# Interleaved order of the input projection's weight chunks, sums of squares from the transposed x, another ring of weight slots

### Which function is being tuned?

```python
h = RMSNorm(x)                                  # x: 512 tokens x 2048
z = h @ W_in + b_in                             # 2048 x 8192: q 1024, k 512, v 512, u 1024, ug 1024, gates 4096
a = softmax(rope(norm(q)) rope(norm(k))^T / sqrt(128)) v @ W_attn_o     # 8 heads, 4 key/value heads
c = silu(LN(depthwise_conv31(u * sigmoid(ug)))) @ W_conv_o
x = x + (sigmoid(g_a) * a + sigmoid(g_c) * c) @ W_out
gt, val = split(RMSNorm(x) @ W_up)              # 2048 x 11264
x = x + (silu(dwconv3(gt)) * val) @ W_down      # 5632 x 2048
y = RMSNorm_final(x)
```

### What was edited?

The 64 chunks of `W_in` come in another order: four groups of (4 of gated units, 1 of keys), two of (4 of queries, 1 of values), two of (4 of gates, 1 of values), then the other six groups of gates. x_all (4.2 MB) and the local rows of x (0.8 MB) are no longer loaded for the sums of squares: ScalarE squares the transposed x, GpSimd adds the 16 squares one by one into `x_acc`, TensorE sums over partitions with `mean_w`. For the local rows TensorE sums all 16 squares. `kv_low`, which overwrites `kv_x`, waits for the square. The bias of the values is added to the attention's output per partition instead of to the values. The places of convolution, softmax, norms and evacuations move, and so do PSUM banks and SBUF regions. The ring has 5 + 3 slots at first (before: 7, with 5 more once the keys and values were done), 8 more from the end of the values on, and 4 near the end of the stage.

```diff
+def plan_order():
+    order = []
+    for n in range(DQ):
+        order += [("glu", n, q) for q in range(DQ)] + [("k", 0, n)]
+    for n in range(2):
+        order += [("q", n, q) for q in range(DQ)] + [("v", 0, n)]
+    for n in range(N_GATE):
+        order += [("gate", n, q) for q in range(DQ)]
+        if n < 2:
+            order.append(("v", 0, 2 + n))
+    return order
...
-N_RING = 7
-N_KV = 5
-N_ATT = 2
-N_MIX = 2
+N_RING = 5
...
-SCORES_AT = 29
+SCORES_AT = 38
...
-LN_MEAN_AT = 48
-LN_VAR_AT = LN_MEAN_AT + 2
-LN_SPREAD_AT = LN_VAR_AT + 2
-CONV_AT = (17, 34)
+GLU_DVE_AT = (6, 11, 16, 20)
+CONV_AT = (16, 25)
+K_DVE_AT = 22
+TURN_K_AT = 31
+Q_DVE_AT = 30
+TURN_Q_AT = 36
+V_STORE_AT = 41
+LN_MEAN_AT = 44
+LN_VAR_AT = 49
+LN_SPREAD_AT = 53
+SILU_AT = 58
...
+def plan_slots():
+    V = [C_OF["v", 0, q] for q in range(DQ)]
+    return ([(-1, N_CHUNKS)] * N_RING
+            + [(-1, 21)] * 2
+            + [(-1, 9)]
+            + [(V[q], N_CHUNKS) for q in range(DQ)] * 2
+            + [(MIX_C - 2, N_CHUNKS)] * 2
+            + [(OUT_C - 1, N_CHUNKS), (OUT_C + 3, N_CHUNKS)])
...
@@ SyncE
-            for q in range(DQ):
-                if q > 0:
-                    load_xt(q)
-                load(K_C + q, w_in[K_G, q])
-                if q in (1, 2):
-                    load_tok(q - 1)
...
+            for c, (kind, n, q) in enumerate(ORDER):
+                group = {"glu": GLU_GROUPS[n % DQ], "k": K_G, "v": V_G, "q": Q_G + n, "gate": GATE_G + n}[kind]
+                load(c, w_in[group, q])
+                if kind == "glu" and q == 2:
+                    load_xt(n)
...
@@ GpSimd
+            for k in range(1, KD):
+                pool.wait_ge(x_squared, k + 1)
+                if k > 1:
+                    pool.wait_ge(x_accumulated, k - 1)
+                first = x_sq[:, 0, :] if k == 1 else x_acc[:, :]
+                pool.tensor_tensor(x_acc[:, :], first, x_sq[:, k % 2, :], ALU.add).then_inc(x_accumulated, 1)
+            pool.wait_ge(meansq_ready, 2)
             root(x_rstd[:, 0:TT], x_ms[:, 0:TT]).then_inc(rstd_ready, 1)
...
@@ ScalarE
-            def squares(t):
-                rows = P if t < TT else LOC
-                act.wait_ge(xtok_loaded[t], 16)
-                act.activation(x_tok[0:rows, t % 2, :], x_tok[0:rows, t % 2, :], ACT.Square,
-                               accum_out=x_ss[0:rows, t:t + 1]).then_inc(squares_summed, 1)
...
+            def x_squares(n):
+                for k in range(KQ * n, KQ * n + KQ):
+                    if k == 2:
+                        act.wait_ge(x_accumulated, 1)
+                    elif k > 2:
+                        act.wait_ge(x_accumulated, k - 1)
+                    act.activation(x_sq[:, k % 2, :], kv_x[:, k, :], ACT.Square).then_inc(x_squared, 1)
...
+            for i, (kind, n, q) in enumerate(ORDER):
+                if kind == "k":
+                    kv_highs(q)
+                split(i)
...
+                if kind == "k":
+                    x_squares(q)
...
@@ VectorE
             def kv_low_of(k):
                 dve.wait_ge(kv_high_ready, k + 1)
+                dve.wait_ge(x_squared, k + 1)
...
+            for i, (kind, n, q) in enumerate(ORDER):
+                if kind == "k":
+                    for k in range(KQ * q, KQ * q + KQ):
+                        kv_low_of(k)
+                split(i)
...
@@ TensorE
-            for q in range(DQ):
-                kv_chunk(K_C + q, 0, q)
-            for q in range(DQ):
-                kv_chunk(V_C + q, 4, q)
...
+            for i, (kind, n, q) in enumerate(ORDER):
+                if i == 0:
+                    pe.wait_ge(loc_low_ready, KQ)
+                if kind == "glu":
+                    if n == 3 and q == 0:
+                        pe.wait_ge(meansq_ready, 1)
+                    three(i, bank[4 + n][0:LOC, :], KQ * q, loc_high, loc_low, q == 0, q == DQ - 1)
+                elif kind == "k":
+                    kv_chunk(i, q)
+                elif kind == "v":
                     if q == 0:
-                        pe.wait_ge(*((k_evacuated, n + 1) if c < Q_C else (glu_evacuated, n - 3)))
-                    three(c, bank[n % 2][0:LOC, :], KQ * q, loc_high, loc_low, q == 0, q == DQ - 1)
+                        pe.wait_ge(k_evacuated, TT)
+                    kv_chunk(i, q)
+                elif kind == "q":
+                    if q == 0:
+                        pe.wait_ge(*((meansq_ready, 2) if n == 0 else (glu_evacuated, 4)))
+                    three(i, bank[6 + n][0:MIX, :], KQ * q, mix_high, mix_low, q == 0, q == DQ - 1)
...
             def turn_q(b):
                 pe.wait_ge(q_roped, 1)
-                pe.wait_ge(v_evacuated, TT)
+                pe.wait_ge(kt_stored, KV_HEADS)
```

More of the change, by code:

```diff
@@ L66 @@
 N_GATE = 2 * D // WIDE
[L69 to L75, removed]
+GLU_GROUPS = (U_G, UG_G, U_G + 1, UG_G + 1)
+def plan_order():
[9 more added lines that the diff above has]
+    return order
+ORDER = plan_order()
+C_OF = {what: c for c, what in enumerate(ORDER)}
+MIX_C = len(ORDER)
 OUT_C = MIX_C + 4 * 4
@@ L145, in round_at @@
     return None
+def plan_slots():
[6 more added lines that the diff above has]
+            + [(OUT_C - 1, N_CHUNKS), (OUT_C + 3, N_CHUNKS)])
+GATE_SLOT = N_RING
+PROD_SLOT = GATE_SLOT + 2
+KV_SLOT = PROD_SLOT + 1
+V_SLOT = KV_SLOT + 2 * DQ
+K_SLOT = V_SLOT + 2
+X_SLOT = K_SLOT + 1
 def plan_ring():
     slots, before, turn = [], [], []
-    holds, turns = {N_RING + s: V_C + s % DQ for s in range(N_KV)}, {}
+    free_after = [free for free, _ in plan_slots()]
+    last_chunk = [last for _, last in plan_slots()]
+    turns = [0] * len(free_after)
+    first = [True] * len(free_after)
     for c in range(N_CHUNKS):
[L154 to L161, removed]
+        slot = min((s for s in range(len(free_after)) if c <= last_chunk[s]), key=lambda s: free_after[s])
         slots.append(slot)
-        before.append(holds.get(slot))
-        holds[slot] = c
-        turns[slot] = turns.get(slot, 0) + (c not in PIECED)
+        before.append(None if first[slot] else free_after[slot])
+        first[slot] = False
+        free_after[slot] = c
+        turns[slot] += c not in PIECED
         turn.append(turns[slot])
@@ L171 @@
 RING_SLOT, RING_BEFORE, RING_TURN = plan_ring()
+PROD_FREE = max(c for c in range(MIX_C) if RING_SLOT[c] == PROD_SLOT) + 1
+assert RING_SLOT[FIN_C] not in RING_SLOT[FIN_C + 1:]
 def pieces_done(c, kk=KQ - 1):
@@ L215, in build @@
         assert cursor[0] <= nc.sbuf_top, (cursor[0], nc.sbuf_top)
-        slot_at = ([r_ring + s * CHUNK * 4 for s in range(N_RING)] + [r_kv + s * CHUNK * 4 for s in range(N_KV)]
-                   + [r_v, r_kt, r_k, r_x + 8 * KB, r_x + 8 * KB, r_cn])
+        slot_at = ([r_ring + s * CHUNK * 4 for s in range(N_RING)] + [r_gates, r_gates + 8 * KB, r_v]
+                   + [r_kv + s * CHUNK * 4 for s in range(2 * DQ)] + [r_v, r_kt, r_k, r_x + 8 * KB])
         w_raw = [at(f"w_raw{s}", [CHUNK], F32, o) for s, o in enumerate(slot_at)]
@@ L347, in build @@
         xt_loaded = [sem(f"xt_loaded{n}") for n in range(DQ)]
-        xt_head_loaded = [sem(f"xt_head_loaded{k}") for k in range(KQ)]
-        xtok_loaded = [sem(f"xtok_loaded{t}") for t in range(TT + 1)]
-        xtloc_loaded = sem("xtloc_loaded")
+        xtloc_loaded = [sem(f"xtloc_loaded{n}") for n in range(KQ)]
         gain_loaded = sem("gain_loaded")
@@ L573, in _ @@
             pool.wait_ge(gain_loaded, 16)
[L574 to L577, removed]
-            pool.wait_ge(meansq_ready, 1)
+            for n in range(KQ):
+                k = slice(KQ * n, KQ * n + KQ)
+                pool.wait_ge(xtloc_loaded[n], 16)
+                pool.tensor_tensor(loc_xg[:, k, :], loc_x[:, k, :],
+                                   col("g_mix", KQ * n, KQ).unsqueeze(2).to_broadcast([P, KQ, LOC]),
+                                   ALU.mult).then_inc(loc_scaled, 1)
+            pool.wait_ge(meansq_ready, 1)
+            root(x_rstd[0:LOC, TT:TT + 1], x_ms[0:LOC, TT:TT + 1]).then_inc(rstd_ready, 1)
+            for k in range(1, KD):
[5 more added lines that the diff above has]
+            pool.wait_ge(meansq_ready, 2)
             root(x_rstd[:, 0:TT], x_ms[:, 0:TT]).then_inc(rstd_ready, 1)
[L580 to L583, removed]
             pool.wait_ge(attn_par_loaded, 16 * 5)
@@ L751, in kv_highs, with loc_squares @@
+            def loc_squares():
+                for n in range(KQ):
+                    k = slice(KQ * n, KQ * n + KQ)
+                    act.wait_ge(xtloc_loaded[n], 16)
+                    act.activation(loc_sq[:, k, :], loc_x[:, k, :], ACT.Square).then_inc(loc_squared, 1)
             def kv_highs(n):
+                act.wait_ge(xt_loaded[n], 16)
                 for k in range(KQ * n, KQ * n + KQ):
-                    kv_high_of(k)
-            def squares(t):
-                rows = P if t < TT else LOC
-                act.wait_ge(xtok_loaded[t], 16)
```

(186 more changed lines are left out.)

260 lines of the change are left out of this document (113 added, 147 removed).

### Where does the old version spend its time?

One profiled execution on the slowest core, in us unless ns is written; L12 is line 12 of the kernel. 1 busy time (PEld: TensorE's weight loads), 2 busy tenths in 40 slices (PEclk: granted clock), 3 DMA queues, 4 the chain that ended last, 5 costly groups with the idle time before them and its releaser, 6 DMA issues.

```text
span 843.0 us, 7823 instructions; the slowest of 8 cores (819.9 to 843.0 us)
## 1 busy us (share of the span) xinstructions
PE 727.2 (86%) x3022; PEld 483.1 (57%) x3022; DVE 642.4 (76%) x419; ACT 522.9 (62%) x449; POOL 247.5 (29%) x140
## 2 busy tenths in 40 slices
PE   6689999996697699899999899897797977878865
PEld 4568887654354467455565556564564645556453
DVE  2434518789789987789899789696797967978776
ACT  3354216753464476767688768476685766767575
POOL 0002770007600102323333552340514415043242
PEclk9778888888999899899999999899999999999998
DMA  8969948996497388999999999999999999999992
GB/s 240 306 227 314 354 183 256 333 349 227 156 341 252 110 292 283 313 353 344 345 330 338 349 343 327 342 348 346 326 344 349 346 331 341 347 344 331 341 324 65
DMA packets 38444, 254.73 MB, mean 302 GB/s; under 512 B 4545, under 2 KB 4867, under 8 KB 8451
## 3 DMA queue, kind: packets, MB, share of 16 engines
q1 hardware_dynamic: 37232, 250.10, 87.7%
q10 hardware_dynamic: 1175, 4.13, 1.8%
HBM read 253.69 MB, written 0.52 MB: 302 GB/s over the span
## 4 chain that ended last, share of the span: by engine, by line
PE 45%; POOL 19%; DVE 15%; ACT 8%; issue 7%; DMA 4%; SPq 2%; ACTq 0%; DVEq 0%; POOLq 0%
PE bank L1319 10%; PE bank L1320 10%; PE bank L1321 10%; DVE w_low L1023 10%; ACT w_high L734 7%; DMA kv_x<-xt_all_dram 4%; POOL f_sum L693 3%; POOL f_tap L694 3%; POOL f_sum L691 3%; POOL f_tap L692 3%; PE bank L1351 3%; PE bank L1352 3%; PE bank L1353 3%; PE bank L1333 2%; PE bank L1334 2%
## 5 line engine op out<-in xcount | busy, mean ns | idle before, releaser
L1023 DVE TENSOR_TENSOR w_low<-w_raw,w_high 128x2048 fp32r<-128x2048 f32 x223 | 523.6, 2364 | 147.6 <-ACT w_high L734 146.3
L734 ACT ACTIVATE w_high<-w_raw 128x2048 fp32r<-128x2048 f32 x223 | 424.1, 1912 | 169.7 <-PE bank L1321 117.8
L1319 PE MATMUL bank<-w_high,loc_high 128*66 128x512 f32 (+1 forms) x224 | 96.6, 431 | 14.5 <-DVE w_low L1023 14.5
L1319 PE MATMUL bank<-w_high,h_high 128*66 128x512 f32 x176 | 74.6, 424 | 32.2 <-DVE w_low L1023 32.1
L691 POOL TENSOR_TENSOR f_sum<-f_near,par 128x256 f32<-128x256 f32 x11 | 26.2, 2382 | 231.3 <-ACT f_near L942 231.3
L1320 PE MATMUL bank<-w_low,loc_high 128*66 128x512 f32 (+1 forms) x224 | 93.7, 418 | 0.0
L1321 PE MATMUL bank<-w_high,loc_low 128*66 128x512 f32 (+1 forms) x224 | 93.4, 417 | 0.0
L1333 PE MATMUL bank<-w_high,u_pair 128*128 128x512 f32 x176 | 74.8, 425 | 15.1 <-DVE w_low L1023 14.4
L1333 PE MATMUL bank<-w_high,h_pair 128*128 128x512 f32 x176 | 72.2, 410 | 11.0 <-DVE w_low L1023 10.8
L1320 PE MATMUL bank<-w_low,h_high 128*66 128x512 f32 x176 | 73.4, 417 | 0.0
L1351 PE MATMUL bank<-w_high,kv_high 128*128 128x512 f32 x128 | 57.4, 448 | 18.0 <-DVE w_low L1023 9.7
(11 more groups left out here) (183 smaller groups left out, 977.6 us busy)
## 6 DMA issues: line engine op xcount, KB each, us to landing
w_raw<-w_up_dram SPq DMA_DIRECT2D x88, 1024.0 KB, 32.1
w_raw<-w_in_dram SPq DMA_DIRECT2D x63, 1024.0 KB, 8.2
w_raw<-w_down_dram SPq DMA_DIRECT2D x40, 1024.0 KB, 32.1
w_raw<-w_out_dram SPq DMA_DIRECT2D x16, 1024.0 KB, 12.4
w_raw<-w_attn_o_dram SPq DMA_DIRECT2D x8, 1024.0 KB, 8.6
w_raw<-w_conv_o_dram SPq DMA_DIRECT2D x8, 1024.0 KB, 8.7
x_tok<-x_all_dram SPq DMA_DIRECT2D x4, 1024.0 KB, 16.7
w_raw<-w_down_dram SPq DMA_DIRECT2D x16, 256.0 KB, 13.8
```

Source lines behind the costliest of these rows:

```text
L734: act.activation(high, w_raw[s][:, :], ACT.Copy).then_inc(high_split, 1)
L1023: dve.tensor_tensor(low[:, :], raw[:, :], high, ALU.subtract).then_inc(low_split, 1)
L1319: pe.matmul(ps, high[:, k0 + kk, :], wh, start=start, stop=False)
```

### How long did it take before?

| | |
|---|---|
| time, median of 3 (lowest to highest) | 839.8 us (836.09 to 842.09) |
| the profiled execution: time, span | 844.77 us, 843.0 us |
| PE, PEld busy | 727.2 us (86%), 483.1 us (57%) |
| DVE, ACT, POOL busy | 642.4 us (76%), 522.9 us (62%), 247.5 us (29%) |
| DMA | 254.73 MB, mean 302 GB/s |
| spans of the cores | 819.9 to 843.0 us |

### Did it help?

The kernel now needs 2.7% more time.

The changed kernel takes 861.48 us (median of 4 runs, 860.31 to 862.99) against 840.13 us before (836.09 to 842.09): ratio 1.0269, 95% interval 1.0228 to 1.031. It is slower by 2.7%, and the forecast was 794 us. Some executions of any kernel here fall into a second state, in which the cores of one die show a lower clock and the time is some per cent longer; ratios compare the others.

A forecast was written before the change was run, and what follows sets the result against it. Loads bind from 360 us on, PE before: PE reaches the last value chunk at 219 us, 178 remaining chunks load in 546 (765), last chunks add 24 (789), leftover starvation 5: 794 us, range 771 to 822.

The forecast's parts named there:

- The loads set the end; what counts is what they leave unused early.: From 360 us on loads bind; 254.73 MB need 747 us of 843, leaving 96 unused, 78 of them before 360 us.
- The failed step: a group of five chunks (four of 12 matmuls, one key chunk of 48) costs TensorE 24.3 us.: Interleaved key and value chunks: 12.1 us for one of these, 3.0 for another; a group's loads take 15.4 us, 18.5 with x.
- The sum: Whole kernel: PE to the last value chunk at 219 us, 546 of loads to 765, 24 for last chunks, 5 starvation: 794.
- The strongest way to the other side: Squares of x: fifteen dependent GpSimd additions at 4.76 us, kv_low waiting for each square, 71 us on the path, giving 865; slower 0.05.
- 5.2 MB less are worth 15 us.: Loads: dropping x_all, most of the local rows and the value bias saves about 5.2 MB or 15 us.
- The later part of the stage would be freed, 5 us left.: Later half of the stage, 215 GB/s in 280:320: convolutions move beside PE-bound chunks, eight slots open after values; 5 us remain.
- TensorE is the limit up to the last value chunk, at 219 us; then the outstanding loads take 546 us and what follows 29.: 42 chunks take PE 199 us plus 20 to start; 178 chunks at 3.07 us then load until 765; 24 and 5 follow.
- A group without waits costs 24.3 us.: PE time for a group of five chunks, at 0.253 us a matmul as in 80:160, where the clock was 0.81.
- A full clock would give 772 us by the same sum.: First stage: with the clock full instead of 0.81 in 80:160, the same sum gives some 772 us.

### Why was the prediction wrong?

The kernel became 2.7% slower because the sums of squares of x were moved into the hand-over ahead of each key chunk. With the squares left out the changed kernel takes 834.2 us, 1.1% less than the kernel before on the same chip (ratio 0.989 instead of 1.027).

- *The loads set the end; what counts is what they leave unused early.* Right. Both kernels read at 339 to 341 GB/s in 500:600. The changed one had read 8.9 MB less of what it needs after a quarter of the span, 26 us at that rate, and won part of it back. With and without squares the changed kernel had moved 60.5 MB when the last value chunk was done, at 275 and at 249 us, and took 585 and 583 us from there.
- *The failed step: a group of five chunks (four of 12 matmuls, one key chunk of 48) costs TensorE 24.3 us.* The sum priced only matmuls and took for granted that the next key chunk's operands would be ready. The profile after shows 34.3 us a group, and with the squares left out 23.9. In a group, ScalarE makes four copies (2.5 us), a split and four squares; GpSimd adds each square; VectorE makes four `kv_low` (the low parts of x for the keys), each waiting for a square, and then the split. From the first of the copies (60.97) to the key chunk's first matmul (76.05) that is 15 us, for which TensorE had 6.4 us of matmuls left. The fourth key chunk was done at 159 us where the sum had 117.
- *What inside it costs.* With four buffers for the squares, so that ScalarE need not alternate with GpSimd, the ratio hardly moved (1.024 against 1.027, on different chips). With fourteen of the fifteen additions left out as well it fell by 15 us: `kv_low` takes 1.8 us beside an addition and 0.75 us without. On one chip, with four buffers, a group took 32.7 us with the additions, 28.9 without them, and 25.0 without squares too. So about half of the loss is the additions' effect on `kv_low`, and half the squares and the wait for them.
- *The strongest way to the other side: the fifteen dependent additions on the path, 71 us, to 865 us.* The path is the one that cost, and it had been given a chance of 0.05. The measured 861 lies near that figure by luck, as two errors cancel: the squares cost 27 us between the two profiles (3.8% or 32 us by the ratios), not 71, and the kernel without them takes 834, not 794. An addition takes 1.35 us, not 4.76, but it also stretches `kv_low` by 1.0 us.
- *5.2 MB less are worth 15 us.* Not shown. In the old order, without these loads, the kernel took 0.2% and 0.5% less on two chips, and on a third 824 us in one run and 840.7 in three. The loads were issued between 7 and 60 us; in 40:80 the DMA engines were busy 0.83 of the time and TensorE 37 of 40 us. That the bytes gave little because TensorE was the limit there is argued, not shown. The sum did not rest on these 15 us.
- *The later part of the stage would be freed, 5 us left.* Right for 280:320, 329 instead of 215 GB/s, but the loads starve earlier instead: 131 to 158 GB/s from 80 to 200 us.
- *TensorE is the limit up to the last value chunk, at 219 us; then the outstanding loads take 546 us and what follows 29.* This holds the rest of the miss, 834 against 794. The sum counted 42 chunks to there, and the order has 40. That makes it 213 us with 180 chunks (188.7 MB) left instead of 178, and hardly changes the total (795). In the kernel without squares the last value chunk was done at 249 us with 189.0 MB left, and it took 583 us from there where this sum has 582. So the whole rest lies ahead of that chunk, 36 us. Of these, 10 us were lost before the first key chunk (42.5 us instead of 32) and 6 up to the fourth (133 instead of 117). The other 20 lie between the keys and the values, where VectorE and not TensorE is the limit for a part: it is busy 37 of 40 us in 160:200, with convolution, key norm and splits. Without the convolutions this stretch is 11.7 us shorter on one chip. What holds the start back and the other 8 us was not tested.
- *A group without waits costs 24.3 us.* The 23.9 us measured without squares match this in part by luck: the granted clock was 0.96 to 0.98 in 40:120 there, not 0.81, and TensorE still idled 10 of those 80 us.
- *A full clock would give 772 us by the same sum.* It would not: 199 us of matmuls at 0.81 are 161 at full clock, 38 us less than 794 is 756. The lower end of the range did not come from the sum.
- *Too few `w_high` buffers*, a rival formed after the result: a fourth, paid for with a ring slot, moved the ratio by 0.7% with the squares and 0.4% without, within the intervals.

The Trainium skill, "SBUF — State Buffer", section "Who interferes with whom", says that a VectorE instruction with two SBUF inputs contends with a GpSimd instruction that reads SBUF. This trace agrees: at 71.97 the addition starts and at 71.99 `kv_low`, which reads `kv_x` and `kv_high`; the addition takes its usual 1.27 us, and `kv_low`, 0.75 us alone, ends at 73.79, 0.55 us behind the addition's end at 73.24.

### What carries over to other kernels?

When chunks of unequal work are interleaved to even out the load, price the preparation of the heavy chunk across all engines, from the moment a buffer comes free to its first matmul, and compare it with the work in hand. In this kernel an addition on GpSimd (1.27 us) and a two-input operation on VectorE (0.75 us) that one semaphore released together took 1.8 us, close to one behind the other: price such a pair so. Do not count saved bytes as saved time before a run has shown it: 5 MB less in the first 80 us would be 15 us or 1.8% at 341 GB/s, and gave 0.2% and 0.5% in the two measurements with a ratio.

### What did the runs show of the hardware?

VectorE and GpSimd each delay the other. Timeline after, at the keys' rotation, VectorE and then GpSimd:

```profile
203.32 2.83 DVE L1071 TENSOR_TENSOR w_low<-w_raw,w_high 128x2048 fp32r<-128x2048 f32 x1
...
208.26 2.87 DVE L1071 TENSOR_TENSOR w_low<-w_raw,w_high 128x2048 fp32r<-128x2048 f32 x1
```

```profile
201.33 2.67 POOL L646 TENSOR_TENSOR k_rope<-k_tok,rope_cs 128x256 f32<-128x256 f32 x1
203.96 2.79 POOL L647 TENSOR_TENSOR k_rope<-k_tok,rope_cs 128x256 f32<-128x256 f32 x1
206.72 0.74 POOL L648 TENSOR_TENSOR k_rope<-k_tok,rope_cs 128x256 f32<-128x256 f32 x1
```

A split that takes 2.3 us alone takes 2.8 here, and a rotation step takes 0.74 us beside a reduction on VectorE (206.07 to 208.34) and 2.8 beside a split. The times fit turns: the split that starts at 203.32 ends 2.1 us behind the rotation step that ended at 204.00, and the next rotation step ends 0.6 us behind that split.

The chips differed in the mean granted clock of the kernel before (0.88 on one, 0.93 to 0.94 on the others) and by about 1% in its time.
